# Summing the rows of a modulation product: one 32-column pick product and transposes, or one single-column product per output column

## The chip, the cores and the metric

The kernel runs on one core of a Trainium2 chip. The metric is the device time of one execution in microseconds (us), the median of a few runs. TensorE (PE) does the matrix products, VectorE (DVE), ScalarE (ACT) and GpSimd (POOL) do the rest, and SyncE (SP) issues most transfers.

## The reference, cut to what matters

Two transformer blocks run one behind the other over 256 tokens of width 1024, all in float32. The second has two layers, whose normalisations and residuals are modulated by columns computed from two vectors, `c` and `c_ctx`:

```
c_sil = silu(c); cc_sil = silu(c_ctx)
for layer in range(2):
    sh1, sc1, g1, sh2, sc2, g2 = split(c_sil @ mod_w[layer] + mod_b[layer], 6)
    csh1, ..., cg2             = split(cc_sil @ mod_w[layer] + mod_b[layer], 6)
    ...
```

`mod_w[layer]` is 1024 x 6144. The product with two vectors, for layer 0 and layer 1, is the work whose last part is changed here. It is called the side product below. The kernel computes it beside the large products of block one's feed-forward part and of layer 0's feed-forward part.

## The kernel before

Activations lie transposed in SBUF: features on the 128 partitions, tokens along the free axis. `Program.linear` runs a list of groups. A group is 512 output features (the last two of the gate and up products only 256), and consists of four blocks of 128 weight columns by all blocks of the contraction; each float32 product appears as two MATMUL records and two weight loads. Group `gi` uses the banks `4*(gi%2)` to `4*(gi%2)+3` of PSUM, so TensorE waits at the start of a group until the group two before it has been emptied by VectorE or ScalarE. Weights come in tiles of 512 x 512 through a ring of four slots; each group of 1024 contracted features has two such tiles. Each call of `linear` is one block, which ends for all engines together.

`SideProduct` is given to three calls of `linear`, called A, B and C here:

- **A**, block one's output projection and gate/up products, 15 groups (the first three are the projection; gate and up alternate), 256 tokens, side product of n = 8 column groups s of 512 columns of layer 0, summed in the groups 5, 6, 7, 8, 10, 11, 12 and 13.
- **B**, block one's down product, 2 groups of 22 contraction blocks, 256 tokens, n = 4: s = 0, 1 summed in group 0 and s = 2, 3 in group 1.
- **C**, layer 0's output projection and gate/up products, 15 groups, 512 tokens, n = 12 of layer 1, summed in the groups 5 to 12.

For each s, VectorE runs 16 instructions (`sum_rows`, L227 and L229): it scales each 128-row block of the 1024 x 512 piece of `mod_w` by the silu of the vector and adds it up, for both vectors. What remains is 128 x 512 partial sums for each of 2n rows; the sum over the 128 partitions is still to be made, and the result must stand as columns on the partitions. VectorE works in the order: `sum_rows` of the group, then the emptying of that group's banks (L2029 and L2031 for a gate group of A, L2050 for an up group of A, L1942 in B, L2354 in C). GpSimd loads the pieces of `mod_w` (L205), each into one of two buffers, as the sums free them.

The last part, before the change: `add_rows` (L239) does 2n products of 32 stationary columns (zeros with a one in one place) against 512 moving columns, in four column strips of the array, which leave the 2n sums as rows of one bank. It stands behind the last but one weight tile of the call's last group, and waits first until the last but one group has been emptied and until all sums are done. `move_rows` (L245) copies the bank, `turn_rows` (L251) turns it by four transposes behind the last product of the call, and `finish` (L263) adds the bias, n instructions of 128 x 8. All of `finish` stands behind the last group's emptying on VectorE.

Of the kernel before, what the change touches and what calls it, by code (L numbers as in the profile page):

```python
# [21 lines left out]
ALU = mybir.AluOpType  # L22
# [3 lines left out]
P = 128  # L26
# [3 lines left out]
DT = D // P  # L30
# [22 lines left out]
GROUP = 512  # L53
# [125 lines left out]
class SideProduct:  # L179


    HALF = DT // 2
    ROWS = 32

    def __init__(self, pr, layer, first, n):
        self.pr, self.first, self.n, self.layer = pr, first, n, layer
        self.w = pr.ins["mod_w_2"][layer]
        self.tiles = pr.arena.take("mod_tiles", 2, self.HALF, GROUP)
        self.sums = pr.arena.take("mod_sums", n, 2, GROUP)
        self.picks = pr.arena.take("mod_picks", 2 * self.ROWS)  # L190
        self.rows = pr.arena.take("mod_rows", GROUP)
        self.full = [pr.counted(f"mod_tile{i}_full") for i in range(2)]
        self.step = pr.counted("mod_sum_step")
        self.picked, self.added = pr.counted("mod_picks_set"), pr.counted("mod_rows_added")
        self.moved, self.turned = pr.counted("mod_rows_moved"), pr.counted("mod_rows_turned")
        self.bank = None

    def load(self, pool):
        for i in range(2 * self.n):
# [3 lines left out]
            c, r = (self.first + i // 2) * GROUP, (i % 2) * self.HALF * P  # L203
            src = self.w[r:r + self.HALF * P, c:c + GROUP].rearrange("(k p) n -> p k n", p=P)
            pool.dma_start(self.tiles[:, i % 2], src).then_inc(self.full[i % 2].sem, 16)  # L205

    def set_picks(self, dve):

        nc, one = self.pr.nc, self.ROWS - 1
        nc.vector.memset(self.picks, 0.0).then_inc(self.picked.sem, 1)  # L210
        dve.wait_ge(self.picked.sem, self.picked.at(1))
        nc.vector.memset(self.picks[:, one:one + 1], 1.0).then_inc(self.picked.sem, 1)

    def sum_rows(self, dve, s):
        nc, cs = self.pr.nc, self.pr.cs
# [13 lines left out]
                        last = nc.vector.scalar_tensor_tensor(acc, w, scale, acc, ALU.mult, ALU.add)  # L229
                last.then_inc(self.step.sem, 1)  # L230

    def add_rows(self, pe, bank):

        nc, one, n = self.pr.nc, self.ROWS - 1, 2 * self.n
        pe.wait_ge(self.picked.sem, self.picked.at(2))
        pe.wait_ge(self.step.sem, self.step.at(DT * self.n))
        for i in range(n):
            g, m = i % 4, i // 4
            last = nc.tensor.matmul(bank[g * self.ROWS:(g + 1) * self.ROWS, :], self.picks[:, one - m:one - m + self.ROWS],  # L239
                                    self.sums[:, i // 2, i % 2], start=m == 0, stop=m == n // 4 - 1)  # L240
        last.then_inc(self.added.sem, 1)

    def move_rows(self, dve, bank):
        dve.wait_ge(self.added.sem, self.added.at(1))
        self.pr.nc.vector.tensor_copy(self.rows, bank).then_inc(self.moved.sem, 1)  # L245

    def turn_rows(self, pe, bank):
        nc = self.pr.nc
        pe.wait_ge(self.moved.sem, self.moved.at(1))
        for j in range(4):  # L250
            last = nc.tensor.transpose(bank[:, j * P:(j + 1) * P], self.rows[:, j * P:(j + 1) * P], self.pr.tab("ident"))  # L251
        last.then_inc(self.turned.sem, 1)

    def finish(self, dve, bank):

        nc, pr, half = self.pr.nc, self.pr, self.n // 2
        dve.wait_ge(self.turned.sem, self.turned.at(1))
        mod = pr.mod[self.layer][:, 4 * self.first:4 * (self.first + self.n), :].rearrange("p (m e j) c -> p e m j c", e=2, j=4)
        bias = pr.cols(f"mod_b{self.layer}", 4 * self.n, 4 * self.first).rearrange("p (m e j) -> p e m j", e=2, j=4)
        src = bank.rearrange("p (j e c m) -> p e m j c", j=4, e=2, c=2)  # L260
        for e in range(2):
            for m in range(half):
                nc.vector.tensor_tensor(mod[:, e, m], src[:, e, m], bias[:, e, m].unsqueeze(2).to_broadcast([P, 4, 2]), ALU.add)  # L263

    def close(self):
        for f in self.full:
            f.advance(16 * self.n)
        self.step.advance(DT * self.n)
        self.picked.advance(2)
        for q in (self.added, self.moved, self.turned):  # L270
            q.advance(1)
        self.pr.arena.free("mod_tiles", "mod_sums", "mod_picks", "mod_rows")

# [840 lines left out]
class Program:  # L1116
# [73 lines left out]
    def linear(self, groups, loads=(), side=None, skip=0, tail=None):  # L1190
# [7 lines left out]
        nc = self.nc  # L1198
# [4 lines left out]
        start, ends, t = [], [], first  # L1203
# [14 lines left out]
        for s in range(side.n if side else 0):  # L1218
            sums[skip + s * (len(groups) - skip - 2 * full) // side.n].append(s)

        def banks(gi):
            return self.bank[4 * (gi % 2):4 * (gi % 2) + 4]

# [23 lines left out]
        with nc.Block() as block:  # L1247
# [4 lines left out]
            @block.tensor  # L1252
            def _(pe):
                for gi, g in enumerate(groups):
                    beside = g.get("beside", ())
                    if gi >= 2:

                        wait_emptied(pe, gi - 2)
                    if gi >= 1:
                        for norm in groups[gi - 1].get("beside", ()):  # L1260
                            norm.taken(pe)
                    total = g["rows"] // P
                    passes = g.get("passes", (None,))
                    for n_pass, tok in enumerate(passes):
                        k0 = 0
                        for i in range(start[gi], ends[gi]):
                            _, nk, width = self.weights[i]
                            self.wait_tile(pe, i)
                            w = self.slot(i)
                            if g["kind"] == "F":  # L1270
                                for j in range(width // P):
                                    for k in range(nk):
                                        if "needs" in g and j == 0:
                                            g["needs"][n_pass].wait_scaled(pe, k0 + k)
                                        a = g["act"](k0 + k)
                                        to = slice(0, a.shape[-1])
                                        if tok is not None:
                                            a, to = a[:, tok], tok
                                        last = nc.tensor.matmul(banks(gi)[j][:, to], w[:, k, j * P:(j + 1) * P], a,  # L1279
                                                                start=k0 + k == 0, stop=k0 + k == total - 1)  # L1280
                            else:
                                n_tok = g["act"](0).shape[-1] // P
                                for j in range(n_tok):
                                    for k in range(nk):
                                        a = g["act"](k0 + k)[:, j * P:(j + 1) * P]
                                        last = nc.tensor.matmul(banks(gi)[j][:, 0:width], a, w[:, k, 0:width],
                                                                start=k0 + k == 0, stop=k0 + k == total - 1)
                            if g.get("held"):
                                if i == ends[gi] - 1:
                                    last.then_inc(held.sem, 1)  # L1290
                            elif n_pass == len(passes) - 1:
                                last.then_inc(used.sem, 1)
                            k0 += nk
                            for norm in beside:
                                if n_pass == 0 and norm.place == i - start[gi]:
                                    if gi:
                                        wait_emptied(pe, gi - 1)
                                    norm.add_up(pe, banks(gi + 1)[norm.bank])
                            if side and gi == len(groups) - 1 and i == ends[gi] - 2:
                                wait_emptied(pe, gi - 1)  # L1300
                                side.add_rows(pe, banks(gi + 1)[0])
                if side:
                    side.turn_rows(pe, banks(len(groups))[1])
                if tail:
                    tail.add_up(pe, banks(len(groups))[0])

# [4 lines left out]

            @block.vector
            def _(dve):
                if side:
                    side.set_picks(dve)
                for gi, g in enumerate(groups):
                    for norm in g.get("beside", ()):
                        norm.root_and_scale(dve, banks(gi + 1)[norm.bank])
                    for s in sums[gi]:
                        side.sum_rows(dve, s)  # L1320
                    if side and gi == len(groups) - 1:
                        side.move_rows(dve, banks(gi + 1)[0])
                    if "vector" in g["evac"]:

                        wait_made(dve, gi)
# [1 line left out]
                            dve.wait_ge(evs["scalar"].sem, evs["scalar"].at(emptied(gi, "scalar")))  # L1327
                        g["evac"]["vector"](dve, banks(gi)).then_inc(evs["vector"].sem, 1)
                if side:
                    side.finish(dve, banks(len(groups))[1])  # L1330
                if tail:
                    tail.root_and_scale(dve, banks(len(groups))[0])

# [26 lines left out]
        n = len(groups)  # L1360
# [1519 lines left out]
```

## Time and profile before

| | |
|---|---|
| median of 3 runs | 3042.35 us (3041.23 to 3046.43) |
| profiled execution, own time | 3046.43 us |
| its span | 3044.6 us |
| granted TensorE clock, mean | 0.962 |
| TensorE busy | 2809.3 us, 92% |
| VectorE busy | 964.3 us, 32% |
| ScalarE, GpSimd busy | 438.5 us, 175.5 us |
| A, B, C in the span | 286 to 489, 489 to 569, 1018 to 1392 us |

The span is from the first to the last instruction; the own time has 1.8 us more around it. Shares are means over the whole span. A granted clock of 1.00 is 2.4 GHz and 0.50 is 1.2 GHz.

### The profile page before, as it was taken

To read this page: it belongs to the slowest core of one execution; us is meant where nothing else is said; L and a number is where in the kernel's file an instruction comes from. 1 tells how busy PE (TensorE), PEld (TensorE's weight loads), DVE (VectorE), ACT (ScalarE), POOL (GpSimd) and SP (SyncE) were. 2 spreads that over 40 slices of the span, in tenths; PEclk is the share of its full clock that TensorE was granted. 3 is DMA by queue.
4 is the path that set the end of the run, shared out by engine and by line. 5 is a ranking of instruction groups with operands and counts; after the bars stand their busy time and mean duration, and the time that the engine had idled before them with its cause. 6 is when DMAs were issued, how large, how long until landed. Compare 5 with 4: busy or idle time off the path is not lost. (4 is left out here: it accounts for less than half of the span.)

```text
span 3044.6 us, 54863 instructions
## 1 busy us (share of the span) xinstructions
PE 2809.3 (92%) x24263; PEld 1632.7 (54%) x24263; DVE 964.3 (32%) x1936; ACT 438.5 (14%) x980; POOL 175.5 (6%) x210
## 2 busy tenths in 40 slices
PE   8999998699889799999979979789999999999998
PEld 6678986444478564444444457645344453434534
DVE  2422586538654326640025654320000000000001
ACT  1401100213332110000023141200000000000001
POOL 0000000000134000000000034000000000000000
PEclk9999999899999899999989989889999999999999
DMA  7234577221300125532222120069999899999995
GB/s 237 97 129 146 190 249 246 90 97 60 83 4 3 56 83 193 202 116 76 76 74 83 71 44 3 11 273 367 341 347 365 329 350 344 348 366 338 349 339 212
DMA packets 181989, 562.28 MB, mean 185 GB/s; under 512 B 28752, under 2 KB 41420, under 8 KB 165370
## 3 DMA queue, kind: packets, MB, share of 16 engines
q1 hardware_dynamic: 160675, 497.73, 45.6%
q0 software_dynamic: 13856, 53.11, 4.9%
q10 hardware_dynamic: 7223, 7.85, 0.9%
q8 instruction: 204, 3.34, 0.4%
q14 instruction: 31, 0.25, 0.0%
HBM read 557.43 MB, written 1.23 MB: 183 GB/s over the span
## 5 line engine op out<-in xcount | busy, mean ns | idle before, releaser
L1279 PE MATMUL bank<-normed,weight_ring 128*128 128x256 f32 (+2 forms) x2528 | 668.1, 425 | 12.7 <-PEq L2165 7.9
L1279 PEld LDWEIGHTS bank<-normed,weight_ring 128*128 128x128 f32 x2528 | 456.6, 192 | 220.7 <-issue 181.4
L2637 PE MATMUL bank<-weight_ring,work 128*32 128x384 f32 (+1 forms) x3072 | 310.7, 560 | 36.0 <-issue 34.8
L680 PE MATMUL bank<-normed,weight_ring 128*128 128x512 f32 (+1 forms) x704 | 281.6, 561 | 24.7 <-PEq L1377 24.7
L2637 PE MATMUL bank<-work 128*32 128x384 f32 (+1 forms) x3072 | 298.0, 540 | 0.0
L1279 PE MATMUL bank<-work,weight_ring 128*128 128x256 f32 (+2 forms) x928 | 282.1, 462 | 4.3 <-PEq L1247 4.3
L229 DVE SCALAR_TENSOR_TENSOR work<-work,small 128x512 f32<-128x512 f32 x336 | 237.7, 749 | 28.4 <-DMA work<-in_mod_w 21.9
L1279 PEld LDWEIGHTS bank<-work,weight_ring 128*128 128x128 f32 x928 | 174.8, 191 | 107.8 <-issue 94.2
L2637 PEld LDWEIGHTS bank<-weight_ring,work 128*32 128x32 f32 x3072 | 100.5, 113 | 235.1 <-issue 235.1
L680 PEld LDWEIGHTS bank<-normed,weight_ring 128*128 128x128 f32 x704 | 135.5, 194 | 169.7 <-issue 165.4
L2637 PEld LDWEIGHTS bank<-work 128*32 128x32 f32 x3072 | 97.4, 110 | 183.6 <-issue 183.6
L2747 DVE TENSOR_TENSOR work<-bank,work 128x512 f32<-128x512 f32 (+1 forms) x48 | 27.0, 618 | 508.1 <-PE bank L2637 508.1
L2657 PE MATMUL bank<-weight_ring,work 128*32 128x256 f32 x3072 | 173.7, 380 | 0.0
L2722 DVE TENSOR_TENSOR work<-bank,work 128x512 f32<-128x512 f32 x36 | 22.4, 684 | 452.5 <-PE bank L2599 452.5
L2657 PEld LDWEIGHTS bank<-weight_ring,work 128*32 128x32 f32 x3072 | 97.4, 110 | 67.0 <-issue 5.8
L2657 PE MATMUL bank<-work 128*32 128x256 f32 x2304 | 129.1, 380 | 0.0
L2657 PEld LDWEIGHTS bank<-work 128*32 128x32 f32 x2304 | 73.2, 110 | 49.4 <-issue 2.7
L2699 ACT ACTIVATE work<-bank 128x512 f32<-128x512 f32 (+1 forms) x48 | 26.1, 544 | 453.8 <-PE bank L2618 453.8
L205 POOL DMA_DIRECT2D work<-in_mod_w x48 | 36.6, 763 | 833.1 <-DVE work L229 499.6
L1946 DVE SCALAR_TENSOR_TENSOR residual<-bank,small,residual 128x256 f32<-128x256 f32 (+1 forms) x44 | 16.9, 454 | 213.2 <-PE bank L1279 213.2
L404 PE MATMUL bank<-work 64*64 64x64 f32 x1280 | 53.0, 222 | 18.6 <-DVE work L457 8.2
L1030 DVE SCALAR_TENSOR_TENSOR work<-work 128x512 f32<-128x512 f32 (+1 forms) x120 | 68.7, 614 | 1.3
(347 smaller groups left out, 2423.4 us busy)
## 6 DMA issues: line engine op xcount, KB each, us to landing
weight_ring<-in_moe_w_down SPq DMA_DIRECT2D x64, 1024.0 KB, 10.4
work<-in_mod_w POOLq DMA_DIRECT2D x48, 1024.0 KB, 6.1
work<-in_moe_w_down SPq DMA_DIRECT2D x48, 1024.0 KB, 10.9
weight_ring<-in_w_in SPq DMA_DIRECT2D x36, 1024.0 KB, 5.4
weight_ring<-in_moe_w_gate SPq DMA_DIRECT2D x32, 1024.0 KB, 5.5
work<-in_moe_w_gate SPq DMA_DIRECT2D x32, 1024.0 KB, 8.5
weight_ring<-in_moe_w_up SPq DMA_DIRECT2D x32, 1024.0 KB, 5.3
work<-in_moe_w_up SPq DMA_DIRECT2D x32, 1024.0 KB, 6.4
```

The source lines that it names most:

```text
L205: pool.dma_start(self.tiles[:, i % 2], src).then_inc(self.full[i % 2].sem, 16)
L229: last = nc.vector.scalar_tensor_tensor(acc, w, scale, acc, ALU.mult, ALU.add)
L404: last = nc.tensor.matmul(B[d][rows[h], hd * CHUNK:(hd + 1) * CHUNK], N[rows[h], lv % 2, 4 * d + hd], XT[rows[h], d, 1, hd], start=True, s ...
L680: last = self.nc.tensor.matmul(self.bank(t)[:, 0:a.shape[-1]], tile[:, j * P:(j + 1) * P], a, start=k == 0, stop=k == DT - 1)
L1030: last = nc.vector.scalar_tensor_tensor(self.per_seq(self.o[:, f]), src, w, self.per_seq(self.o[:, f]), ALU.mult, ALU.add)
L1279: last = nc.tensor.matmul(banks(gi)[j][:, to], w[:, k, j * P:(j + 1) * P], a, start=k0 + k == 0, stop=k0 + k == total - 1)
L1946: last = self.nc.vector.scalar_tensor_tensor(self.xT[:, t, tok], src, column(t), self.xT[:, t, tok], ALU.mult, ALU.add)
L2637: last = nc.tensor.matmul(self.bank[3 * up + a][g * R:(g + 1) * R, 0:n], xg[:, k, a * R:(a + 1) * R], w[:, g * n:(g + 1) * n], start=k == ...
L2657: last = nc.tensor.matmul(self.bank[a][g * R:(g + 1) * R, 0:SEQ], hid[:, kk, a], w[:, at:at + SEQ], start=kk == 0, stop=kk == 2 * n_down - 1)
L2699: nc.scalar.activation(to, self.bank[6 + i % 2][:, 0:n].rearrange("p (b g r) -> p b g r", b=nb, g=4), ACT.Copy).then_inc(moved.sem, 1)
L2722: last = nc.vector.tensor_tensor(part, self.bank[3 + g], part, ALU.add)
L2747: nc.vector.tensor_tensor(hk[:, s, a, 0:n], self.bank[3 + a][:, 0:n], hk[:, s, a, 0:n], ALU.mult).then_inc(mult.sem, 1)
```

## The change

`add_rows`, `move_rows` and `turn_rows` go, with the pick tile and its two memsets. Instead `columns` makes, for one s, eight products: the stationary operand is a 128 x 128 piece of the partial sums, and the moving operand is one column of ones. Each leaves one finished column of the result, on the 128 partitions, in the columns of a bank beyond the 256 that the group uses (in C in the banks 2 and 3 of the last two groups, which use only two of their four). `columns` for an s runs at the start of the group two behind the one in which s was summed. In C all twelve run at the start of the last two groups, s = 0 to 5 ahead of group 13 and s = 6 to 11 ahead of group 14. In A the s = 0 to 6 run ahead of the groups 7, 8, 9, 10, 12, 13 and 14, and s = 7 behind the last product. In B all four run behind the last product: s = 0, 1 once group 0 has been emptied and s = 2, 3 once group 1 has. `finish` has 4n instructions of 128 x 2 in place of n of 128 x 8, with the bias as a per-partition scalar.

```diff
-    def add_rows(self, pe, bank):
-        nc, one, n = self.pr.nc, self.ROWS - 1, 2 * self.n
-        pe.wait_ge(self.picked.sem, self.picked.at(2))
-        pe.wait_ge(self.step.sem, self.step.at(DT * self.n))
-        for i in range(n):
-            g, m = i % 4, i // 4
-            last = nc.tensor.matmul(bank[g * self.ROWS:(g + 1) * self.ROWS, :], self.picks[:, one - m:one - m + self.ROWS],
-                                    self.sums[:, i // 2, i % 2], start=m == 0, stop=m == n // 4 - 1)
-        last.then_inc(self.added.sem, 1)
-
-    def move_rows(self, dve, bank):
...
-    def turn_rows(self, pe, bank):
...
+    def place(self, s, j):
+        at = 256 + 2 * (4 * s + j)
+        return self.pr.bank[self.banks[s][j % len(self.banks[s])]][:, at:at + 2]
+
+    def columns(self, pe, s, banks):
         nc = self.pr.nc
+        self.banks[s] = banks
+        pe.wait_ge(self.step.sem, self.step.at(DT * (s + 1)))
         for j in range(4):
+            for c in range(2):
+                last = nc.tensor.matmul(self.place(s, j)[:, c:c + 1], self.sums[:, s, c, j * P:(j + 1) * P],
+                                        self.pr.tab("ones")[:, 0:1], start=True, stop=True)
+        last.then_inc(self.products.sem, 1)
+
+    def finish(self, dve):
+        nc, pr = self.pr.nc, self.pr
+        dve.wait_ge(self.products.sem, self.products.at(self.n))
+        for s in range(self.n):
+            for j in range(4):
+                tile = 4 * (self.first + s) + j
+                nc.vector.tensor_scalar(pr.mod[self.layer][:, tile, :], self.place(s, j), pr.col(f"mod_b{self.layer}", tile), None, ALU.add)
...
+        columns = [[] for _ in range(len(groups) + 2)]
+        for gi in range(len(groups)):
+            for i, s in enumerate(sums[gi]):
+                columns[max(gi + 2, len(groups) - 2 + (s >= side.n // 2)) if full else gi + 2].append(s)
...
+                    for s in columns[gi]:
+                        side.columns(pe, s, [4 * (gi % 2) + j for j in range(2 if full else 0, 4)])
...
-                            if side and gi == len(groups) - 1 and i == ends[gi] - 2:
-                                wait_emptied(pe, gi - 1)
-                                side.add_rows(pe, banks(gi + 1)[0])
                 if side:
-                    side.turn_rows(pe, banks(len(groups))[1])
+                    for gi in range(max(0, len(groups) - 2), len(groups)):
+                        if columns[gi + 2]:
+                            wait_emptied(pe, gi)
+                        for s in columns[gi + 2]:
+                            side.columns(pe, s, [4 * (gi % 2) + j for j in range(4)])
```

## Rows read from the trace of the kernel before

**Rows 1.** The page, busy time: engine, busy us, share, instructions.

```profile
PE 2809.3 (92%) x24263; PEld 1632.7 (54%) x24263; DVE 964.3 (32%) x1936; ACT 438.5 (14%) x980; POOL 175.5 (6%) x210
```

**Rows 2.** Windows of A's end, of B and of C (busy us, instructions, clock, DMA).

```profile
415.37:476.40 61.03, 51.76 (x240) 45.22 (x238) 57.81 (x102) 3.41 (x8) 4.49 (x6) 0.96 0.71 241
489.20:567.30 78.10, 78.09 (x368) 67.25 (x369) 45.27 (x71) 0.00 (x0) 6.06 (x8) 1.00 0.71 245
1092.00:1389.50 297.50, 297.50 (x770) 138.18 (x770) 144.23 (x220) 15.99 (x31) 16.95 (x22) 1.00 0.45 152
```

**Rows 3.** Timeline of TensorE in A: start, length, line, shapes, count, idle before.

```profile
312.63 7.31 PE L1279 MATMUL bank<-normed,weight_ring 128*128 128x128 f32 x64
...
321.57 145.56 PE L1279 MATMUL bank<-normed,weight_ring 128*128 128x128 f32 x720
476.42 6.44 PE L239 MATMUL bank<-work 128*32 128x512 f32 x32 [9.29 <-DVE work L2031]
482.80 3.72 PE L1279 MATMUL bank<-normed,weight_ring 128*128 128x256 f32 x16
```

**Rows 4.** Timelines of ScalarE and VectorE at the end of A.

```profile
456.81 1.71 ACT L2043 ACTIVATE work<-work 128x256 f32<-128x256 f32 x4 [25.92 <-PE bank L1279]
...
459.62 1.41 DVE L2050 TENSOR_TENSOR work<-bank,work 128x256 f32<-128x256 f32 x4
...
468.00 5.76 DVE L229 SCALAR_TENSOR_TENSOR work<-work,small 128x512 f32<-128x512 f32 x8 [1.82 <-DMA work<-in_mod_w]
...
474.59 1.78 DVE L2031 SCALAR_TENSOR_TENSOR work<-bank,work 128x255 f32<-128x255 f32 x4
...
487.56 0.76 DVE L2050 TENSOR_TENSOR work<-bank,work 128x256 f32<-128x256 f32 x2 [3.93 <-ACT work L2043]
488.24 0.67 DVE L263 TENSOR_TENSOR small<-bank,work 128x8 f32<-128x8 f32 x8
```

**Rows 5.** Timelines of TensorE and VectorE at the end of B.

```profile
561.89 1.92 PE L239 MATMUL bank<-work 128*32 128x512 f32 x16
563.75 3.72 PE L1279 MATMUL bank<-work,weight_ring 128*128 128x256 f32 x16
...
568.84 0.37 DVE L263 TENSOR_TENSOR small<-bank,work 128x8 f32<-128x8 f32 x4
```

**Rows 6.** Timelines of TensorE and VectorE at the end of C.

```profile
1377.19 5.36 PE L239 MATMUL bank<-work 128*32 128x512 f32 x48
1382.48 7.13 PE L1279 MATMUL bank<-normed,weight_ring 128*128 128x512 f32 x16
...
1390.85 0.96 DVE L263 TENSOR_TENSOR small<-bank,work 128x8 f32<-128x8 f32 x12
```

**Rows 7.** Timeline of the router's eight-column products and the transposes behind them.

```profile
1977.47 6.97 PE L2402 MATMUL bank<-work,normed 128*128 128x8 f32 x32 [10.15 <-PEq L1720]
...
1984.29 3.45 PE L2406 MATMUL bank<-tables,normed 128*128 128x128 f32 x16
```

**Rows 8.** Windows around falls and rises of the granted clock (columns as in rows 2).

```profile
1977.40:1984.10 6.70, 6.63 (x32) 6.67 (x33) 0.00 (x0) 0.00 (x0) 0.00 (x0) 0.50 0.00 0
...
1987.00:1987.50 0.50, 0.50 (x5) 0.50 (x3) 0.00 (x0) 0.00 (x0) 0.00 (x0) 0.60 0.00 0
...
1990.50:1991.00 0.50, 0.00 (x0) 0.00 (x0) 0.00 (x0) 0.50 (x1) 0.00 (x0) 0.81 0.00 0
...
471.50:472.00 0.50, 0.00 (x0) 0.00 (x0) 0.50 (x2) 0.00 (x0) 0.00 (x0) 0.88 1.07 397
...
1393.00:1393.50 0.50, 0.50 (x3) 0.21 (x2) 0.00 (x0) 0.00 (x0) 0.00 (x0) 0.98 1.06 414
...
1396.50:1397.00 0.50, 0.50 (x2) 0.12 (x1) 0.00 (x0) 0.00 (x0) 0.00 (x0) 0.61 0.00 0
```

**Rows 9.** Groups by line and shape: count, busy us and mean ns.

```profile
L404 PE MATMUL bank<-work 64*64 64x64 f32 x1280 | 53.0, 222 | 18.6 <-DVE work L457 8.2 <-POOL work L502 5.5 <-ACT work L478 4.7
...
L2083 DVE TENSOR_SCALAR small<-small,work 128x2 f32<-128x2 f32 x32 | 4.4, 225 | 0.6 <-PEq L1247 0.3 <-PEq L1377 0.3
L263 DVE TENSOR_TENSOR small<-bank,work 128x8 f32<-128x8 f32 x24 | 2.0, 156 | 0.0
```

More of the change, by code:

```diff
@@ L182 @@
     HALF = DT // 2
-    ROWS = 32
     def __init__(self, pr, layer, first, n):
@@ L189, in __init__ @@
         self.sums = pr.arena.take("mod_sums", n, 2, GROUP)
-        self.picks = pr.arena.take("mod_picks", 2 * self.ROWS)
-        self.rows = pr.arena.take("mod_rows", GROUP)
         self.full = [pr.counted(f"mod_tile{i}_full") for i in range(2)]
         self.step = pr.counted("mod_sum_step")
-        self.picked, self.added = pr.counted("mod_picks_set"), pr.counted("mod_rows_added")
-        self.moved, self.turned = pr.counted("mod_rows_moved"), pr.counted("mod_rows_turned")
-        self.bank = None
+        self.products = pr.counted("mod_columns_made")
+        self.banks = {}
     def load(self, pool):
@@ L205, in load @@
             pool.dma_start(self.tiles[:, i % 2], src).then_inc(self.full[i % 2].sem, 16)
[L207 to L212, printed above, removed]
     def sum_rows(self, dve, s):
@@ L243, in move_rows @@
-    def move_rows(self, dve, bank):
-        dve.wait_ge(self.added.sem, self.added.at(1))
-        self.pr.nc.vector.tensor_copy(self.rows, bank).then_inc(self.moved.sem, 1)
-    def turn_rows(self, pe, bank):
+    def place(self, s, j):
+        at = 256 + 2 * (4 * s + j)
+        return self.pr.bank[self.banks[s][j % len(self.banks[s])]][:, at:at + 2]
+    def columns(self, pe, s, banks):
         nc = self.pr.nc
-        pe.wait_ge(self.moved.sem, self.moved.at(1))
+        self.banks[s] = banks
+        pe.wait_ge(self.step.sem, self.step.at(DT * (s + 1)))
@@ L250, in turn_rows @@
         for j in range(4):
[L251 to L263, printed above, removed]
+            for c in range(2):
+                last = nc.tensor.matmul(self.place(s, j)[:, c:c + 1], self.sums[:, s, c, j * P:(j + 1) * P],
+                                        self.pr.tab("ones")[:, 0:1], start=True, stop=True)
@@ L268, in close @@
         self.step.advance(DT * self.n)
[L269 to L272, printed above, removed]
+        self.products.advance(self.n)
+        self.pr.arena.free("mod_tiles", "mod_sums")
 def in_step(solve, scan=None):
@@ L1313, in _ @@
             def _(dve):
-                if side:
-                    side.set_picks(dve)
                 for gi, g in enumerate(groups):
@@ L1320, in _ @@
                         side.sum_rows(dve, s)
-                    if side and gi == len(groups) - 1:
-                        side.move_rows(dve, banks(gi + 1)[0])
                     if "vector" in g["evac"]:
@@ L1329, in _ @@
                 if side:
-                    side.finish(dve, banks(len(groups))[1])
+                    side.finish(dve)
                 if tail:
```

## The prediction

> **What bounds the kernel now.** I read the page first: TensorE is busy for 92% of the span and VectorE for 32% [rows 1]. A mean says nothing of the three calls that the change touches, so I took their windows. The reader is to see in the third that TensorE has no gap at all in C, 297.5 us of 297.5, and in the second that it has none in B [rows 2]. Whatever is put onto TensorE there lengthens the kernel by its whole length. The end of A is different: in the first window TensorE is idle for 9.3 us while VectorE works 57.81 of 61.03 us [rows 2]. The timelines show why. TensorE reaches the place of `add_rows` at 467.1 (321.57 + 145.56) and waits there 9.29 us for the emptying of group 13 [rows 3], because on VectorE that emptying stands behind the last `sum_rows` and ends at 476.4 (474.59 + 1.78) [rows 4]. So A's end is set by a chain that goes through both engines.
>
> **What is removed.** In A: the 9.29 us wait and the 32 records of L239, 6.4 us (476.42 to 482.80; they run at the low clock) [rows 3]. In B: 1.86 us (561.89 to 563.75) [rows 5]. In C: 5.3 us (1377.19 to 1382.48) [rows 6]. The copy of the bank, the memsets and the four transposes are hidden: copy and memsets lie in VectorE's idle time, and the transposes beside the last emptying. Should that cover be gone, they are under 2 us a call. Old `finish`: 0.67, 0.37 and 0.96 us [rows 4 to 6].
>
> **The price of one product.** A product of `columns` has 128 x 128 stationary values and one moving column, and the trace has no such record. The nearest are the router's: same stationary size, eight moving columns. 32 records take 6.82 us (1977.47 to 1984.29), 0.213 us each, at a granted clock of 0.50 [rows 7, 8]. Behind them 16 transposes with 128 moving columns take the same 0.21 us each, so the moving columns don't set this pitch; the weight load does. At the high clock 64 records with 128 moving columns take 7.15 us (312.63 to 319.78, where the next ones begin; 7.31 less the last one's tail), 0.11 us [rows 3]. That is my price: 0.11 us a record at the high clock, 0.213 at the low. From below, the shortest pitch anywhere is that of 64 x 64 pieces, 53.0 us for 1280 records, 0.041 [rows 9]; from above, 0.213. I take 0.11, since the router's records have the same stationary operand and come to it when halved. One s is 8 products, 16 records: 1.76 us.
> The Trainium skill (TensorE: Matmul & The Clock Gate, LDWEIGHTS) gives a load as its columns divided by 1.2 per ns, 107 ns for 128 columns, without a clock in the formula. The row at the high clock agrees (0.11), the row at the low clock does not (0.213). By the page a low clock would cost nothing extra in the products, and the sum below would be some 30 us; by the rows it is 49.
>
> **The clock under these products.** This is the uncertain step. During the 6.7 us of the router's products TensorE was busy without a gap and the granted clock stayed at 0.50; it rose only at about 1987.4, when the 128-column transposes had run for 3.1 us [rows 7, 8]. Elsewhere it comes back 3.4 us after it fell, under dense products (1393.48 to 1396.89, from the shares 0.98 and 0.61 of the windows) [rows 8]. So a stream of loads with hardly a moving column seems to count as idleness. After the last dense record (or transposes) it fell 4.75 us later (467.13 to 471.88), 3.4 us (1390.05, the end of C's transposes, to 1393.48) and 3.1 us (1987.74 to 1990.81) [rows 3, 7, 8]. I take 3.6 us, and 1.7 us for the return: 3.4 us of dense work at half speed.
>
> **C.** Twelve s are 192 records in two unbroken bursts of 96, each 10.6 us at the high clock. With the clock falling: 3.6 us for the first 33, then 63 x 0.213 = 13.4, then 1.7 for the return, 18.7 us a burst, 37.4 for both. The waits for the sums cost nothing: TensorE already waits for the emptying behind them. `finish` becomes 48 instructions of 128 x 2 with a per-partition scalar; the nearest, L2083, takes 4.4 us for 32, 0.137 each: 6.6 us against 0.96. Bounds: 0.08 (2.0 us for 24 of L263) and 0.225, if they didn't overlap [rows 9]. It stands behind the last emptying, with nothing over it. C: 37.4 - 5.3 + 5.6 = +37.7; with a steady clock 21.2 - 5.3 + 5.6 = +21.5.
>
> **B.** TensorE's last dense record now ends at 567.47 (563.75 + 3.72), 1.86 us earlier after the change: 565.6 [rows 5]. Then come all 64 records, of which the second half waits for group 1's emptying, done long before. Steady clock 7.0 us, 572.6; falling clock 3.6 + 31 x 0.213 = 10.2 us, 575.8. `finish`, 16 x 0.137 = 2.2 us and 0.1 us for the signal, ends at 574.9 or 578.1, against 569.2 (568.84 + 0.37) [rows 5]: +5.7 or +8.9. The norm behind starts at the low clock: +0.5 with the fall.
>
> **A.** Five s (8.8 us) now stand ahead of the end of group 12. ScalarE's pass over it ended at 458.5 and will end at 467.3; VectorE's emptying of group 12 moves from 459.6 to there, 7.7 us, and the rest of its chain with it, less up to 1.8 us of waiting for a transfer that now has more time [rows 4]. Group 13 is emptied at 476.4 + 7.7 - 1.8 = 482.3. TensorE: 467.1 + 7 x 1.76 + 3.4 (the second tile) = 482.9, then s = 7 until 484.7. VectorE empties group 14 by 484.7 and has 32 x 0.137 = 4.4 us of `finish`: 489.1, against 488.9 [rows 3, 4]. So the 15.7 us freed at `add_rows` go back: 12.3 to products, the rest to `finish` and the chain. A: +0.2. TensorE is without dense work from 482.9 to 489.4, so B starts at the low clock: +1.7. What is late next is only the following call.
>
> **Sum.** 0.2 + 1.7 + 8.9 + 0.5 + 37.7 = +49 us. Against the profiled execution's 3046.43 (span 3044.6 and 1.8 around it) that is 3095. That execution is the slowest of the three; on their median, 3042.35, it is 3091.
>
> **Rivals.**
> *The clock holds.* For it: in the first us of a burst it surely does, and not rising is not yet falling. Against it: the router's 6.7 us. Sum: 0.2 + 1.7 + 5.7 + 21.5 = +29, 3071. Chance 0.22.
> *The clock also falls in A's short bursts.* A burst of 1.76 us between dense groups could be enough; seven times 1.7 us is at most 12, a part hidden in VectorE's chain: about +57, 3099. Chance 0.08.
> *The load hides, and the change is faster.* One mechanism: each load goes beside the product before it and the pitch is that of one moving column. With a pitch p the sum is 315 p (192 in C, 64 in B, 59 in A's chain) less 7.5 (A -6.3, B -1.3, C +0.3, with the waits gone), so it decides at p = 0.024 us; the lowest pitch of the trace, 0.041, would still give +5, 3048. At p = 0.02 it would be 3041, and at 0.01 it would be 3038. The router's rows speak against it. Chance 0.03.
> The Trainium skill (TensorE: Matmul & The Clock Gate, Back-to-back issue gap) puts the gap of 1 to 64 moving columns at about 60 cycles, 25 ns; an estimate from it would put the change at the point of no difference, and no row with 128 stationary columns shows such a gap.
> *The other prices are off,* with sums outside all these: 0.07.
>
> **How the numbers follow.** The likeliest, that the clock falls in B and C alone, has 0.60: 3091. Its own range is 3080 to 3098, for falls 3.0 to 6 us into a burst and `finish` at either bound. To hold 8 in 10 the range takes in the steady clock below and the falls in A above: 3067 to 3101. A change of 0.2% (6 us) is about what can be told. Faster needs the hidden load: 0.03; within 0.2%: 0.02; slower: 0.95.
>
> **What would show it.** Records of `columns` 0.11 us apart and 0.21 late in a burst; a granted clock of 0.50 in C's two bursts, ahead of groups 13 and 14; in A no gap of 9 us on TensorE; `finish` of 6.6 us at the end of C. I am wrong if the pitch is under 0.05 us, or if the clock stays at 1.00 through C's bursts.

## The result, and the profile after

The change makes the kernel slower: 3096.0 us (median of 4 runs, 3094.3 to 3099.2) against 3044.4 us for the kernel before on the same chip, a ratio of 1.0172 (95% interval 1.016 to 1.0185), +51.6 us. The profiled execution has a span of 3096.6 us against 3044.6, +52.0. The forecast was 3091, +49.

The calls are cut apart by the first record of TensorE behind each one. Two timelines of TensorE in the changed kernel, A and B first (start, length, line, shapes, count, idle before); L1265 are the large products (L1279 before), L234 the products of `columns`, L1382 the norm behind B:

```profile
286.84 24.77 PE L1265 MATMUL bank<-normed,weight_ring 128*128 128x256 f32 x160 [0.85 <-PEq L1586]
...
374.33 1.84 PE L234 MATMUL bank<-tables,work 128*128 128x1 f32 x16
376.03 14.06 PE L1265 MATMUL bank<-normed,weight_ring 128*128 128x256 f32 x64
...
474.83 1.84 PE L234 MATMUL bank<-tables,work 128*128 128x1 f32 x16
476.54 7.15 PE L1265 MATMUL bank<-normed,weight_ring 128*128 128x256 f32 x32
483.53 1.84 PE L234 MATMUL bank<-tables,work 128*128 128x1 f32 x16
489.87 79.12 PE L1265 MATMUL bank<-work,weight_ring 128*128 128x256 f32 x352 [4.50 <-PEq L1231]
568.82 8.69 PE L234 MATMUL bank<-tables,work 128*128 128x1 f32 x64
580.43 6.21 PE L1382 MATMUL bank<-work,tables 128*128 128x256 f32 x16 [2.91 <-ACT work L1366]
```

And C:

```profile
1028.25 17.38 PE L1265 MATMUL bank<-normed,weight_ring 128*128 128x512 f32 x36 [4.70 <-PEq L2148]
...
1366.84 17.98 PE L234 MATMUL bank<-tables,work 128*128 128x1 f32 x96
1384.68 16.64 PE L1265 MATMUL bank<-normed,weight_ring 128*128 128x512 f32 x32
1401.16 18.15 PE L234 MATMUL bank<-tables,work 128*128 128x1 f32 x96
1419.17 16.47 PE L1265 MATMUL bank<-normed,weight_ring 128*128 128x512 f32 x32
1443.37 36.91 PE L1265 MATMUL bank<-work,weight_ring 128*128 128x512 f32 x80 [7.73 <-PEq L1231]
```

The same points of the kernel before are 286.24, 489.20, 569.96, 1017.80 and 1392.11 in its timeline of TensorE. Subtracting gives where the 52.0 us lie:

| from the first record of | to that of | before | after | more | forecast |
|---|---|---|---|---|---|
| the span | A | 286.24 | 286.84 | +0.6 | 0 |
| A | B | 202.96 | 203.03 | +0.1 | +0.2 |
| B | the norm behind it | 80.76 | 90.56 | +9.8 | +10.6 |
| the norm | C | 447.84 | 447.82 | 0.0 | +0.5 |
| C | the call behind it | 374.31 | 415.12 | +40.8 | +37.7 |
| the call behind C | the end of the span | 1652.49 | 1653.23 | +0.7 | 0 |

The reader is to see three things in the timelines. In A the gap of 9.29 us of [rows 3] is gone, and in its place stand eight bursts of 16 records, 1.70 us each (374.33 to 376.03), seven of them ahead of the last large products. In C two bursts of 96 take 17.8 and 18.0 us, not the 10.3 that 96 x 0.107 would give. And the 32 large records behind each burst take 16.5 us (1384.68 to 1401.16).

The new last step on VectorE in A, B and C, which answers to L263 in [rows 4 to 6]:

```profile
485.41 4.16 DVE L244 TENSOR_SCALAR small<-bank,work 128x2 f32<-128x2 f32 x32
...
577.55 2.12 DVE L244 TENSOR_SCALAR small<-bank,work 128x2 f32<-128x2 f32 x16 [7.11 <-PE bank L234]
...
1436.88 6.18 DVE L244 TENSOR_SCALAR small<-bank,work 128x2 f32<-128x2 f32 x48
```

That is 0.13 us an instruction, as forecast. In B it waits 7.11 us for the products, in A and C for nothing.

The granted clock, in windows of the changed kernel (us of the window, busy time and instructions of PE, PEld, DVE, ACT, POOL, then granted clock, DMA share, GB/s). The first two are bursts in A, the next three C's first burst before, at and after the fall, then the rise behind it, the falls in C's second burst and in B's, and the fall and rise between A and B:

```profile
374.33:376.03 1.70, 1.70 (x17) 1.70 (x16) 1.66 (x3) 1.50 (x4) 0.00 (x0) 1.00 1.02 419
389.93:391.63 1.70, 1.70 (x17) 1.70 (x16) 1.50 (x4) 0.00 (x0) 0.53 (x1) 1.00 0.48 113
...
1366.84:1369.58 2.74, 2.74 (x27) 2.74 (x25) 2.48 (x4) 0.00 (x0) 0.00 (x0) 1.00 0.43 118
...
1369.00:1370.00 1.00, 1.00 (x10) 1.00 (x9) 0.52 (x1) 0.00 (x0) 0.00 (x0) 0.79 1.01 354
...
1369.58:1384.68 15.10, 15.10 (x72) 15.10 (x73) 0.00 (x0) 0.00 (x0) 0.00 (x0) 0.50 0.04 14
...
1390.00:1391.00 1.00, 1.00 (x4) 0.52 (x3) 0.00 (x0) 0.00 (x0) 0.00 (x0) 0.97 0.00 0
...
1403.00:1404.00 1.00, 1.00 (x9) 1.00 (x10) 0.00 (x0) 0.00 (x0) 0.00 (x0) 0.85 0.83 303
...
574.00:575.00 1.00, 1.00 (x8) 1.00 (x8) 0.00 (x0) 0.00 (x0) 0.00 (x0) 0.63 0.00 0
...
488.00:489.00 1.00, 0.00 (x0) 0.00 (x0) 1.00 (x10) 0.00 (x0) 0.00 (x0) 0.97 0.08 27
...
495.00:496.00 1.00, 1.00 (x4) 0.80 (x4) 0.21 (x1) 0.00 (x0) 0.00 (x0) 0.62 1.05 401
```

TensorE is busy for the whole of C's burst (PE and PEld both 15.10 of 15.10 us), and yet the clock falls from 1.00 to 0.50 at 1369.6, 2.7 us into it, and stays there for the rest and for 5.4 us of large products behind (until 1390.06). In the second burst it falls after 2.5 us, in B's after 5.4. In A's bursts of 1.7 us it doesn't fall. The pitch of the products follows: 27 records in 2.74 us at 1.00 (a few straddle the edges), 72 in 15.10 us, 0.21 each, at 0.50. In each burst's windows the weight loads (PEld) are busy throughout, at either clock.

### The profile page after: what moved, and what is told of

Read it like the earlier page. It is cut to its first block and busy times, and to the rows that moved or that the text cites. A ratio compares the mean times of both kernels' runs of the same rounds, so it can differ in the third digit from the quotient of the medians.

```text
span 3096.6 us, 55478 instructions
## 1 busy us (share of the span) xinstructions
PE 2859.8 (92%) x24539; PEld 1691.2 (55%) x24539; DVE 972.9 (31%) x1999; ACT 438.2 (14%) x980; POOL 175.3 (6%) x210
## 5 line engine op out<-in xcount | busy, mean ns | idle before, releaser
L1265 PE MATMUL bank<-normed,weight_ring 128*128 128x256 f32 (+2 forms) x2528 | 674.7, 428 | 13.3 <-PEq L2148 7.9
L1265 PEld LDWEIGHTS bank<-normed,weight_ring 128*128 128x128 f32 x2528 | 458.0, 192 | 221.7 <-issue 182.7
L1265 PE MATMUL bank<-work,weight_ring 128*128 128x256 f32 (+2 forms) x928 | 285.4, 467 | 12.2 <-PEq L1231 12.2
L1265 PEld LDWEIGHTS bank<-work,weight_ring 128*128 128x128 f32 x928 | 177.3, 193 | 116.4 <-issue 102.0
## 6 DMA issues: line engine op xcount, KB each, us to landing
weight_ring<-in_moe_w_down SPq DMA_DIRECT2D x64, 1024.0 KB, 10.3
```

## The experiments

Each kernel is given by its difference from the kernel before as measured beside it: 3042.5 us for the first four, 3042.1 for the last three, 3044.4 for the changed kernel. The medians of one kernel thus differ by some 2 us, and differences of that size between two experiments say nothing. The changed kernel has +51.6 on this scale.

### 1. The same products with 128 moving columns

```diff
+    def wide(self, s, j, c):
+        at = 256 + 2 * (4 * s + j) + c
+        return self.pr.bank[self.banks[s][j % len(self.banks[s])]][:, at:at + P]
...
-                last = nc.tensor.matmul(self.place(s, j)[:, c:c + 1], self.sums[:, s, c, j * P:(j + 1) * P],
-                                        self.pr.tab("ones")[:, 0:1], start=True, stop=True)
+                last = nc.tensor.matmul(self.wide(s, j, c), self.sums[:, s, c, j * P:(j + 1) * P],
+                                        self.pr.tab("ones"), start=True, stop=True)
```

> The changed kernel (3096.0 us), but each product has all 128 columns of ones as its moving operand instead of one, so that its result is written 128 times; the first of the 128 columns is what is used. Nothing else moves. Theory (the weight load sets the pitch, and a stream of one-column products counts as idle for the clock): the pitch stays 0.107 us, the granted clock holds at 1.00 in C's two bursts and in B's, so each of C's bursts takes 10.3 us instead of 18.0 and the 2.7 us lost while the clock comes back behind each are gone, and B's takes 6.9 instead of 8.7: 15.4 + 5.4 + 1.8, about 22 us less, 3074. Rival (a product of this form costs about 0.19 us in a long run whatever the clock): no change, 3096, or more, since 128 times the columns are moved.

Measured: 3073.9 us, ratio 1.0104 (1.0087 to 1.0121), +31.5, so 20 us less than the changed kernel. C takes 395.3 us (1025.73 to 1421.07), 19.8 less than in the changed kernel, and B 2.1 less. The timeline of TensorE in C:

```profile
1364.27 10.88 PE L238 MATMUL bank<-tables,work 128*128 128x128 f32 x96
1374.99 13.90 PE L1269 MATMUL bank<-normed,weight_ring 128*128 128x512 f32 x32
1388.72 10.88 PE L238 MATMUL bank<-tables,work 128*128 128x128 f32 x96
1399.44 13.90 PE L1269 MATMUL bank<-normed,weight_ring 128*128 128x512 f32 x32
```

And windows of it inside the first burst, and across the end of the second:

```profile
1368.00:1373.00 5.00, 5.00 (x48) 5.00 (x47) 0.00 (x0) 0.00 (x0) 0.00 (x0) 1.00 0.00 0
...
1392.00:1403.00 11.00, 11.00 (x78) 9.09 (x77) 0.00 (x0) 0.00 (x0) 0.00 (x0) 1.00 0.13 48
```

A burst takes 10.72 us (1364.27 to 1374.99), 0.112 a record, where it had taken 17.8; the large products behind are back at 13.73 us. With 128 times the moving columns a record costs hardly more at the high clock (0.112 against 0.106 in A), and the clock stays at 1.00. This separates the two parts of the price: the pitch isn't set by the moving columns, and the low clock doesn't come with the stream of loads as such, but with loads that have one moving column each. That the weight load sets the pitch fits PEld being busy for the whole of each window, here and in A; no run changed the size of the load to show it. The rival, one price per record of this form in a long run whatever the clock, would have left the time at 3096.

### 2. The same products spread among the large ones

```diff
         for j in range(4):
             for c in range(2):
+                yield
                 last = nc.tensor.matmul(self.place(s, j)[:, c:c + 1], self.sums[:, s, c, j * P:(j + 1) * P],
...
-                    for s in columns[gi]:
-                        side.columns(pe, s, [4 * (gi % 2) + j for j in range(2 if full else 0, 4)])
+                    def due(todo=columns[gi], gi=gi):
+                        for s in todo:
+                            yield from side.columns(pe, s, [4 * (gi % 2) + j for j in range(2 if full else 0, 4)])
+                    pieces = due()
...
+                                        for _ in range(3):
+                                            next(pieces, None)
```

> The changed kernel, but in C the products of columns are not done in two bursts of 48 ahead of groups 13 and 14: three of them stand behind each of the 16 large products of those groups. A and B as in the changed kernel. Theory, if the mixture of 0.86 us of large products and 0.64 us of one-column products is enough to hold the clock: C's 96 records a group cost 10.3 us instead of 18.0 and nothing is lost at the return, 3096 - 15.4 - 5.4 = 3075. If the clock falls in the mixture too, both groups run at half speed throughout, 48 us each instead of 34.5: 3123. Rival (0.19 us a record whatever stands around it): 3096.

Measured: 3075.5 us, ratio 1.0112 (1.0095 to 1.0129), +33.0. C takes 394.4 us (1026.26 to 1420.64), 20.7 less than in the changed kernel; B, which is not edited, 90.6 as there. Its timeline and its clock in group 13 of C:

```profile
1370.54 1.10 PE L1271 MATMUL bank<-normed,weight_ring 128*128 128x512 f32 x2
1371.48 0.72 PE L235 MATMUL bank<-tables,work 128*128 128x1 f32 x6
1372.07 1.10 PE L1271 MATMUL bank<-normed,weight_ring 128*128 128x512 f32 x2
```

```profile
1366.50:1391.00 24.50, 24.50 (x130) 16.85 (x129) 0.92 (x2) 1.08 (x2) 0.00 (x0) 1.00 0.23 74
```

Six one-column records take 0.59 us (1371.48 to 1372.07), 0.10 each, and the clock stays at 1.00 over the 24.5 us. The same instructions in another order cost 20.7 us less, so about half of C's loss came from their standing together. The other half stays: C still takes 20.1 us more than before.

### 3. One product of eight

This kernel leaves out seven of the eight products of each s, so its modulation columns are not those of the reference.

```diff
-        for j in range(4):
-            for c in range(2):
-                last = nc.tensor.matmul(self.place(s, j)[:, c:c + 1], self.sums[:, s, c, j * P:(j + 1) * P],
-                                        self.pr.tab("ones")[:, 0:1], start=True, stop=True)
+        last = nc.tensor.matmul(self.place(s, 0), self.sums[:, s, 0, 0:P],
+                                self.pr.tab("ones")[:, 0:2], start=True, stop=True)
...
-                nc.vector.tensor_scalar(pr.mod[self.layer][:, tile, :], self.place(s, j), pr.col(f"mod_b{self.layer}", tile), None, ALU.add)
+                nc.vector.tensor_scalar(pr.mod[self.layer][:, tile, :], self.place(s, 0), pr.col(f"mod_b{self.layer}", tile), None, ALU.add)
```

> The changed kernel with one product per s in place of eight (two moving columns of ones, for the first 128 of the 512 columns and for c alone); the other seven products are left out and the last step reads that one result in their place, so its 4n instructions stay. What is left of the change is then everything except the products: the wait of 9.3 us in A and the old products gone, the longer last step, the late start of B at the low clock. Theory: A -6.3 + 0.8, the start of B at the low clock +2.9, B -1.3 + 0.9, C +0.3 + 2.6, together about 0: 3044. Rival (a good part of the loss is in the last step or in the clock between the calls, not in the products): 3060 or more.

Measured: 3041.1 us, ratio 1.0000 (0.9991 to 1.0010). A takes 195.3 us (284.78 to 480.09), 7.7 less than before, where 5.5 less was expected; B 83.5, 2.8 more; C 376.7, 2.4 more. So the loss is in the products, and without most of them A does gain. The rest of the change comes out even, as expected.

```profile
463.54 7.15 PE L1263 MATMUL bank<-normed,weight_ring 128*128 128x256 f32 x32
473.91 0.38 PE L232 MATMUL bank<-tables,work 128*128 128x2 f32 x2 [3.22 <-DVE work L2012]
480.09 78.51 PE L1263 MATMUL bank<-work,weight_ring 128*128 128x256 f32 x352 [5.79 <-PEq L1229]
```

In this timeline of TensorE at A's end the wait for VectorE (L2012, group 13's emptying) is there again, 3.22 us, but nothing large is queued behind it.

### 4. The old way in C alone

```diff
+class SideRows:
+    rows_way = True
...
-                self.linear(groups, side=SideProduct(self, 1, 0, 12), skip=5)
+                self.linear(groups, side=SideRows(self, 1, 0, 12), skip=5)
```

> The changed kernel with the old way (pick products, copy, transposes, short last step) in C alone; A and B keep the change. Theory: C's 40.8 us are gone and A and B keep theirs, 3096.0 - 40.8 = 3055. Rival (what is saved in C is lost in the calls behind it, which then start at another clock): above 3062.

Measured: 3056.4 us, ratio 1.0044 (1.0027 to 1.0060), +13.9. C takes 374.35 us (1030.60 to 1404.95) as before (374.31), A 203.0 and B 90.5 as in the changed kernel. The 40.8 us of C are its own. The whole gains 37.7 us, 3 less than 40.8, which is near what medians differ by. The rival's 3062 or more is excluded.

### 5 and 6. The kernel before, without the wait in A

Run 5 moves the pick products behind the last product of A:

```diff
+        late = bool(side) and not full and groups[-1]["kind"] == "F" and self.weights[end - 1][2] <= 256
...
-                            if side and gi == len(groups) - 1 and i == ends[gi] - 2:
+                            if side and not late and gi == len(groups) - 1 and i == ends[gi] - 2:
                                 wait_emptied(pe, gi - 1)
                                 side.add_rows(pe, banks(gi + 1)[0])
+                if late:
+                    side.add_rows(pe, banks(len(groups) - 1)[2])
...
-                    if side and gi == len(groups) - 1:
+                    if side and not late and gi == len(groups) - 1:
                         side.move_rows(dve, banks(gi + 1)[0])
...
+                if late:
+                    side.move_rows(dve, banks(len(groups) - 1)[2])
```

> The kernel before with one step of A moved: the pick products stand behind the last large product of the call instead of ahead of its last weight tile, in a bank that the last group leaves free, and the copy of their bank stands behind the last emptying. Theory (TensorE's wait of 9.3 us in A and the low clock behind it are lost time only because large products are queued behind the wait): the last group ends at 470.6 instead of 486.4, VectorE's chain ends group 13 at 476.4 and group 14 at 478.3, then come copy, transposes and last step, until 482.5 instead of 488.9: 6.4 us less than before. Rival (the chain through VectorE sets A's end and moves nothing): no change.

Run 6 leaves them and sums one group earlier:

```diff
-            sums[skip + s * (len(groups) - skip - 2 * full) // side.n].append(s)
+            sums[skip + s * (len(groups) - skip - 2 * full - spare) // side.n].append(s)
...
-        self.linear(groups, side=SideProduct(self, 0, 0, 8), skip=5)
+        self.linear(groups, side=SideProduct(self, 0, 0, 8), skip=4, spare=1)
```

> The kernel before with A's sums one group earlier each (groups 4 to 7 and 9 to 12 instead of 5 to 8 and 10 to 13), nothing else. Theory (the wait in A stands only because the last sum is ahead of group 13's emptying on VectorE): group 13 is emptied by 466.4, before TensorE comes to the pick products at 467.1, these run at the high clock in 3.4 us, the last product ends at 473.9, and A ends about 12.5 us earlier: 3030. Rival (VectorE is then late at an earlier group, since a pair of groups needs 28.4 us of it and 27.6 of TensorE): 3 us or less gained.

Measured: run 5 3036.3 us, ratio 0.9979 (0.9970 to 0.9988), -5.8; run 6 3030.5 us, ratio 0.9966 (0.9954 to 0.9978), -11.6. A takes 195.2 us in run 5 (7.8 less than before, where 6.4 was expected) and 190.8 in run 6 (12.2 less, where 12.5 was expected). Run 6 is faster than both kernels of this study.

In run 5 TensorE still waits, now for the sums alone, but nothing large is queued behind the wait:

```profile
473.05 5.18 PE L239 MATMUL bank<-work 128*32 128x512 f32 x32 [3.17 <-DVE work L229]
```

TensorE waits 3.17 us here instead of 9.29, and A ends 7.8 us earlier though VectorE's order is the same: that much of the wait's cost came from the large products behind it. The timelines of run 6 of TensorE and of VectorE at A's end answer to [rows 3, 4]:

```profile
466.20 3.64 PE L239 MATMUL bank<-work 128*32 128x512 f32 x32
469.77 3.72 PE L1279 MATMUL bank<-normed,weight_ring 128*128 128x256 f32 x16
473.33 0.60 PE L251 MATMUL bank<-tables,work 128*128 128x128 f32 x4
476.17 24.20 PE L1279 MATMUL bank<-work,weight_ring 128*128 128x256 f32 x111 [2.25 <-PEq L1247]
```

```profile
462.85 0.88 DVE L2029 TENSOR_SCALAR work<-bank,work 128x256 f32<-128x256 f32 x2 [2.22 <-PE bank L1279]
463.76 1.78 DVE L2031 SCALAR_TENSOR_TENSOR work<-bank,work 128x255 f32<-128x255 f32 x4
```

VectorE now waits for TensorE (2.22 us) and group 13 is empty at 465.5, ahead of the pick products at 466.20. They have no gap before them and take 3.6 us instead of 6.4, at the high clock.

### 7. The changed kernel with the sums earlier

The edit of run 6, made to the changed kernel.

> The changed kernel with the same edit as the run before: A's sums one group earlier each. Theory (in the changed kernel A's end is set by TensorE, which has the products on it, and VectorE's chain is no longer what it waits for): all eight s now stand ahead of the last large product, TensorE ends at about 484.6 plus 1.8 for emptying and 4.2 for the last step, 490.6 against 489.6: no gain, 3096 to 3097. Rival (the chain through VectorE still sets A's end): 5 us or more gained, 3091 or less.

Measured: 3098.5 us, ratio 1.0184 (1.0170 to 1.0198), +56.4, where 3096 to 3097 was expected. A takes 204.8 us (286.90 to 491.70), 1.8 more than the 203.0 of the changed kernel. No gain, as the theory had it. The emptying of A's last group on VectorE, in the changed kernel and then in this one:

```profile
484.74 0.76 DVE L2033 TENSOR_TENSOR work<-bank,work 128x256 f32<-128x256 f32 x2 [1.56 <-ACT work L2026]
...
486.59 0.76 DVE L2033 TENSOR_TENSOR work<-bank,work 128x256 f32<-128x256 f32 x2 [7.01 <-ACT work L2026]
```

VectorE is idle for 7.01 us instead of 1.56, for ScalarE, which itself waits for TensorE's last large products. These come later than in the changed kernel, since the last s now has its burst ahead of them and not behind: that is the 1.8 us. The same edit that is worth 12.2 us in A of the kernel before is worth nothing in the changed one, whose end of A waits for TensorE. The rest of the difference to +51.6, some 3 us, isn't in A, and its cause stays open.

## Why the prediction was right, and where its terms were off

**The price of a product.** Forecast 0.11 us a record at the high clock and 0.213 at the low, from the router's products and from records with 128 moving columns. Measured 0.106 in A (1.70 / 16) and 0.21 in C (15.10 / 72). Run 1 shows the first half of the reason given, that the moving columns don't set the pitch; that the weight load does is argued from the busy loads, not shown by a run. The Trainium skill (TensorE: Matmul & The Clock Gate, LDWEIGHTS) has 107 ns for a load of 128 columns; by that the trace agrees at the high clock, and at the low clock it has twice as much.

**The clock falls in B's and C's bursts and not in A's.** Right in each place, and its price is shown by runs 1 and 2, which keep the clock by two different means and gain 19.8 and 20.7 us in C. The sizes were off. The fall came after 2.7 and 2.5 us in C and after 5.4 in B, for 3.6 assumed; the return took 5.4 us of large products in C, 5.0 the second time, where I had taken 3.4 from the trace of before. The term "1.7 for the return" measured 2.7 and 2.6 (16.48 us for the 32 large records behind the first burst against 13.73 in run 1, 16.47 against 13.90 behind the second). With this and the earlier fall, 18.7 us a burst became 20.6: 3.8 us for both. Of that 0.4 comes back in the last step (5.2 us more than before, not 5.6) and 0.3 elsewhere, which leaves the 3.1 us by which C was too low.

**B.** Forecast +8.9 for the end and +1.7 for the start at the low clock. The end came cheaper: the burst took 8.7 us, not 10.2, since the clock held longer. The start came dearer: the clock was low from 489.0 to 495.8, so that the large products took 78.95 us (489.87 to 568.82) against 76.24 before (489.20 to 567.30 [rows 2], less the 1.86 of the old products), 2.7 more. Together 9.8 for 10.6: the two errors, 1.8 too much and 1.0 too little, partly cancel, which is luck. The 0.5 us of the norm behind didn't appear. A window of the kernel before shows why it was small at best: there, too, the clock falls, at 570.9, when the norm's products have run for 0.9 us.

```profile
570.00:571.00 1.00, 1.00 (x4) 0.64 (x4) 0.00 (x0) 0.52 (x2) 0.00 (x0) 0.93 0.62 217
```

**A.** Forecast +0.2, measured +0.1. TensorE's last large record was forecast for 482.9 and ends at 483.5, 0.6 of which is the later start. The 15.7 us freed did go into products and the last step; run 7 shows that A's end is then TensorE's.

**The sum.** +49 for +51.6. C was 3.1 us too low, B and the norm behind it 1.3 too high, so the total is nearer than its largest term.

**What was costed at nothing.** The waits for the sums: in A and C there is none (no such gap stands before any L234 record), as reasoned.

**The rivals.** The steady clock (3071, +29) didn't happen, but its price is borne out where the clock is kept: run 1 has +31.5. That the clock falls in A too is excluded: it is 1.00 in all eight bursts there. The hidden load is excluded by the pitch of 0.106 (0.098 at the lowest, in run 2). Two things were wrong in the sum given for it. The parts named for "less 7.5" add up to 7.3, and the 1.7 us of B's late clock was left out; with it they are 5.6, and the point of decision is 0.018 us. And 0.041 us is not the lowest pitch of the trace of before. Its timeline of TensorE has this:

```profile
865.85 0.69 PE L378 MATMUL bank<-work 64*64 64x64 f32 x32
866.37 1.11 PE L388 MATMUL bank<-work 64*64 64x64 f32 x32
```

That is 0.016 us a record (32 in 0.52), for pieces of a quarter of the size, so the bound from below should have been 0.016, which lies under the point of decision. The choice of 0.11 didn't rest on it. Run 3 tests the constant part of the line: with an eighth of the products the kernel equals the one before.

## What to carry to other kernels

Price a product by the pitch of records with the same stationary operand, not by its moving columns alone: in C, 96 one-column products of 128 stationary columns cost more here than 24 products of 512 moving columns in 32-column strips (41 us against 5, and still 21 with the clock kept in run 1). Don't put many narrow products in one unbroken run, or, as here, the clock falls under them and stays low for what follows; between large ones they cost half. And before removing a wait by adding work to the engine that is busy all the time, ask what the waited-for engine does last: VectorE's sums moved one group earlier took the same wait away and gained 12 us in A, where the change gained none.

## What the runs showed of the hardware

A TensorE that the profile shows busy without a gap can have its clock halved: in C's bursts, at 100% busy, the granted clock fell from 2.4 to 1.2 GHz after 2.5 to 2.7 us of products with one moving column. The same products with 128 moving columns, at the same busy share, held it at 2.4 GHz for all 10.7 us. The Trainium skill (TensorE: Matmul & The Clock Gate, The HAM clock gate) says that the clock follows how busy TensorE has been of late; with the busy share of the profile these rows don't agree, since it was 100% in both. The way back took from 3.1 us [rows 7, 8] to 5.9 us (489.87 to 495.8) of dense records, so that the same fall has no fixed price. Run 1 changes the moving columns and, with them, the columns written; which of the two keeps the clock was not tried.
